# GELU as one ScalarE function, and a second tile's dots among the first tile's V rows

## The edit

- GELU becomes one ScalarE activation (`Gelu_apprx_tanh`), for the fetched dots and for the dense blocks. Of the three VectorE operations of a dense block one is left, the product with the gates; the halves go out of the share's scale factors, and the buffers `dense_inner` go.
- The gather order is a list. Behind V row 16 of tile 0, one U row of tile 1 is requested after every third, later after every second V row: 48 of tile 1's 128 U rows are requested before the last V row of tile 0.
- VectorE dots these 48 among the ranking of tiles 3 and 4. Tile 1's ranking (position 3) is cut: a first head pair before tile 3's ranking, a second between tiles 3 and 4, a third among the one-hots of tile 4, the rest later. Tile 1 has its own `best_kept`.
- The row-wise copy of tile 1's activations is turned before the V rows; tile 3's keys are turned at V row 62 (was 52), its gates built from V row 64 on (was 54). Tile 4's one-hots no longer have a dot each behind them, but one for four. The first dense block stands behind row 57 of tile 1 (was 40). The ring has 13 buffers up to request 182 (was 169).

```diff
-LATE_RING, EARLY_ROWS = 8, 169
+LATE_RING, EARLY_ROWS = 8, 182
-FIRST_ROW, LAST_ROW, LATE_TURN = 40, 508, 200
+FIRST_ROW, LAST_ROW, LATE_TURN = 57, 508, 200
+FIRST_TURN, FIRST_BUILD = 62, 64
...
+def row_requests():
+
+    order = [(0, 0, k) for k in range(SLOTS)]
+    mixed = 0
+    for k in range(SLOTS):
+        order.append((0, 1, k))
+        if 16 <= k < 64 and k % 3 == 0 or k >= 64 and k % 2 == 1:
+            order.append((1, 0, mixed))
+            mixed += 1
+    order += [(1, 0, k) for k in range(mixed, SLOTS)] + [(1, 1, k) for k in range(SLOTS)]
+    return order + [(2, phase, k) for phase in range(2) for k in range(SLOTS)]
...
-                def tanh(i, h):
-                    cubed = m.cube[:, h * HALF:(h + 1) * HALF]
-                    eng.wait_ge(cube_ready, 2 * i + h + 1)
-                    eng.activation(cubed, cubed, ACT.Tanh, scale=0.7978845608028654).then_inc(tanh_ready, 1)
+                def gelu(i, h):
+                    at = slice(h * HALF, (h + 1) * HALF)
+                    eng.wait_ge(used_v, rows_used(REQUEST_OF[i, 0, (h + 1) * HALF - 1])[0])
+                    eng.activation(m.cube[:, at], m.acts[:, at], ACT.Gelu_apprx_tanh).then_inc(gelu_ready, 1)
...
                 def keep_block(b):
...
-                    eng.activation(m.dense_acts[b % 2], acts, ACT.Copy).then_inc(acts_kept, 1)
-                    eng.activation(m.dense_inner[b % 2], acts.rearrange("p (d t) -> p d t", d=ND), ACT.Square, scale=0.044715 ** 0.5).then_inc(
+                    eng.activation(m.dense_acts[b % 2], m.ps[:, 6 + u % 2, 0:NT], ACT.Gelu_apprx_tanh).then_inc(
                         unit_kept.sem, unit_kept.one("unit", u))
...
-                def gate_acts(b):
-
-                    eng.wait_ge(act_tanh, b + 1)
-                    eng.wait_ge(acts_gated, b + 1)
-                    acts = m.dense_acts[b % 2].rearrange("p (d t) -> p d t", d=ND)
-                    eng.scalar_tensor_tensor(acts, m.dense_inner[b % 2], 1.0, acts, ALU.add, ALU.mult).then_inc(acts_ready, 1)
-
                 def dense_block(b):
-                    if b > 0:
-                        gate_acts(b - 1)
-                    acts, inner = m.dense_acts[b % 2], m.dense_inner[b % 2]
-                    eng.wait_ge(acts_kept, b + 1)
                     eng.wait_ge(*unit_kept("unit", block_unit(b)))
-                    eng.scalar_tensor_tensor(inner, inner, 1.0, acts.rearrange("p (d t) -> p d t", d=ND), ALU.add, ALU.mult).then_inc(inner_ready, 1)
-                    eng.wait_ge(inner_ready, b + 1)
                     if b % GROUP == 0:
                         eng.wait_ge(gates_loaded[b // GROUP % 2], 16 * (b // GROUP // 2 + 1))
-                    acts = acts.rearrange("p (c t) -> p c t", c=CHUNKS)
-                    eng.tensor_tensor(acts, acts, gate_part(b), ALU.mult).then_inc(acts_gated, 1)
+                    acts = m.dense_acts[b % 2].rearrange("p (c t) -> p c t", c=CHUNKS)
+                    eng.tensor_tensor(acts, acts, gate_part(b), ALU.mult).then_inc(acts_ready, 1)
...
-                rank(1, 0, 4)
+                PAIRS_STEPS = RANK_STEPS - SHARE_STEPS
+                rank(3, 0, 4)
                 weigh(0, 1)
-                rank(1, 4, RANK_STEPS)
+                rank(3, 4, HEAD_PAIR_STEPS)
                 for i in range(RANK_STEPS):
-                    rank(2, i, i + 1)
-                    if i >= 8 and i % 2 == 0 and i < 8 + 2 * SUBS:
-                        onehots(0, (i - 8) // 2)
-                rank(3, 0, HEAD_PAIR_STEPS)
-                for k in range(SLOTS):
+                    rank(1, i, i + 1)
+                    if i % 5 == 3 and i // 5 < 16:
+                        dot(1, i // 5)
+                rank(3, HEAD_PAIR_STEPS, 2 * HEAD_PAIR_STEPS)
+                for b in range(SUBS):
+                    rank(2, b * PAIRS_STEPS // SUBS, (b + 1) * PAIRS_STEPS // SUBS)
+                    onehots(0, b)
+                    dot(1, 16 + b)
+                rank(2, PAIRS_STEPS, RANK_STEPS)
+                for b in range(SUBS):
+                    onehots(1, b)
+                    rank(3, 2 * HEAD_PAIR_STEPS + b * HEAD_PAIR_STEPS // SUBS, 2 * HEAD_PAIR_STEPS + (b + 1) * HEAD_PAIR_STEPS // SUBS)
+                    if b % 4 == 3:
+                        dot(1, 48 + b // 4)
+                for k in range(56, SLOTS):
                     dot(1, k)
-                    if k < SUBS:
-                        onehots(1, k)
-                    if k == 6:
+                    if k == 58:
                         eng.wait_ge(used_t, SLOTS)
                         residual(0, sum_in_banks(4))
...
```

More of the change, by code:

```diff
@@ L1546, in rank_step @@
     h, k = 2 * (i // HEAD_PAIR_STEPS), i % HEAD_PAIR_STEPS
+    best = m.best_kept if t == 1 else m.best
     if h == HEADS:
@@ L1549, in rank_step @@
         if k == 0:
-            eng.tensor_tensor(m.shifted, m.best, m.best[:, :, 0:1].broadcast_to((P, HEADS, TOPK)), ALU.subtract).then_inc(
+            eng.tensor_tensor(m.shifted, best, best[:, :, 0:1].broadcast_to((P, HEADS, TOPK)), ALU.subtract).then_inc(
                 sems.best_shifted, 1)
@@ L1591, in rank_step @@
         for c in range(2):
-            o.mark(top16_step(eng, k - 1, m.best[:, h + c, :], m.pos[:, h + c, :], m.cand[:, c, :], m.scratch[:, c * 256:(c + 1) * 256]))
+            o.mark(top16_step(eng, k - 1, best[:, h + c, :], m.pos[:, h + c, :], m.cand[:, c, :], m.scratch[:, c * 256:(c + 1) * 256]))
     elif k == 6:
@@ L1625, in turn_unit @@
 def turn_unit(d):
-    return d * (1 + SUBS + ROW_UNITS)
+    return ROW_UNITS + d * (1 + SUBS)
 def build_unit(d, b):
@@ L1637, in row_unit, with by_tensor, ring_place @@
 def row_unit(t, b):
-    return (1 + SUBS if t == 1 else 2 * (1 + SUBS) + ROW_UNITS + BLOCKS_BEFORE_TURN) + b
+    return (0 if t == 1 else ROW_UNITS + 2 * (1 + SUBS) + BLOCKS_BEFORE_TURN) + b
 def block_unit(b):
     return 2 * (1 + SUBS) + ROW_UNITS + b + (ROW_UNITS if b >= BLOCKS_BEFORE_TURN else 0)
+def row_requests():
[8 more added lines that the diff above has]
+    return order + [(2, phase, k) for phase in range(2) for k in range(SLOTS)]
+REQUESTS = row_requests()
+REQUEST_OF = {r: j for j, r in enumerate(REQUESTS)}
+def by_tensor(j):
+    return REQUESTS[j][:2] == (0, 1)
+def ring_place(j):
+    if j < EARLY_ROWS:
+        return j % RING, j // RING, j - RING if j >= RING else None
+    i = j - EARLY_ROWS
+    return i % LATE_RING, EARLY_ROWS // RING + i // LATE_RING, j - LATE_RING if i >= LATE_RING else EARLY_ROWS - RING + i
 class RankSemaphores:
@@ L1655, in rows_used @@
 def rows_used(j):
-    by_t = min(max(j + 1 - SLOTS, 0), SLOTS)
+    by_t = sum(by_tensor(i) for i in range(j + 1))
     return j + 1 - by_t, by_t
[L1663 to L1668, removed]
 def stage_experts(nc, m, l):
@@ L1681, in stage_experts @@
     SHARES_BEHIND = {3: 96, 4: 88}
-    EARLY_BUILD = {54 + 2 * b: b for b in range(SUBS)}
+    EARLY_BUILD = {FIRST_BUILD + 2 * b: b for b in range(SUBS)}
     BLOCK_BEHIND = {r: [b for b in range(NKEY) if block_behind(b) == r] for r in range(4 * SLOTS)}
@@ L1702, in stage_experts @@
         first_turned, diags_ready = sem("first_h_turned"), sem("weight_diagonals_ready")
-        cube_ready, tanh_ready, gelu_steps, weights_ready = sem("cube_ready"), sem("tanh_ready"), sem("gelu_steps"), sem("weights_ready")
+        gelu_ready, weights_ready = sem("gelu_ready"), sem("weights_ready")
         tokens_stored, sums = sem("tokens_stored"), sem("residual_steps")
@@ L1708, in stage_experts @@
         u_loaded, v_loaded = [sem(f"table_u_loaded{k}") for k in range(TABLE_U)], [sem(f"table_v_loaded{k}") for k in range(TABLE_V)]
-        acts_kept, inner_ready, acts_gated, act_tanh, acts_ready, v_used = (sem(f"dense_{n}") for n in (
-            "acts_kept", "inner_ready", "acts_gated", "tanh_ready", "acts_ready", "block_added"))
+        acts_ready, v_used = sem("dense_acts_ready"), sem("dense_block_added")
         def place_of(j):
@@ L1760, in load_gates @@
                     if g >= 2:
-                        eng.wait_ge(acts_gated, GROUP * (g - 1))
+                        eng.wait_ge(acts_ready, GROUP * (g - 1))
                     to = m.gate_group[g % 2].rearrange("p (c x) -> p c x", c=CHUNKS)
@@ L1829, in _ @@
                 rstd(0)
-                for i in range(len(FETCHED)):
-                    for phase, table in enumerate((m.inp["peer_u"], m.inp["peer_v"])):
-                        for k in range(SLOTS):
[L1833 to L1852, removed]
@@ new lines, in _ @@
+                for j, (i, phase, k) in enumerate(REQUESTS):
+                    table = m.inp["peer_v"] if phase else m.inp["peer_u"]
+                    if phase == 0 and k % (2 * TOPK) == 0:
+                        eng.wait_ge(sems.experts_ready, HEADS // 2 * i + k // (2 * TOPK) + 1)
+                    if j in ADD_BEFORE:
+                        add_output(ADD_BEFORE[j])
+                    if j in RSTD_BEFORE:
+                        rstd(RSTD_BEFORE[j])
```

(101 more changed lines are left out.)

## What the kernel has to compute

```python
g = jax.nn.softmax(best, axis=-1).astype(x.dtype)
act = jax.nn.gelu(jnp.einsum('nhkd,nd->nhk', U[idx], x))
return jnp.einsum('nhk,nhkd->nd', g * act, V[idx])
```

## Where the time went without the edit

| what | value |
|---|---|
| time, median of 3 | 4896.74 us (4895.52 to 4900.41) |
| profiled execution: time, span | 4902.44 us, 4900.6 us |
| busy: PE, DVE, ACT, POOL | 4319.5, 3534.7, 1158.6, 2105.7 us |
| row gathers | 1,536 requests, 805.40 MB (0.524 MB each) |
| all traffic | 1,280.08 MB, mean 261 GB/s |

### One profiled run, no edit

The page is one execution under the profiler, slowest core; times in us unless marked ns, Lnnn a source line. Parts: engine busy times, 40 slices in busy tenths (PEclk is TensorE's granted clock), DMA queues, the critical chain, the costliest instruction groups (busy, mean ns, idle before and its releaser), DMA issues. The chain is left out here.

```text
span 4900.6 us, 51932 instructions
## 1 busy us (share of the span) xinstructions
PE 4319.5 (88%) x17506; PEld 2775.0 (57%) x17506; DVE 3534.7 (72%) x7391; ACT 1158.6 (24%) x2886; POOL 2105.7 (43%) x1842
## 2 busy tenths in 40 slices
PE   8989969999848989999979898899996598899998
PEld 3368847544445555655544786565454465555655
DVE  6947665896587898777730676669956788977777
ACT  2112252214551111111110223422254411111111
POOL 0013240764345556665510233326643365566654
PEclk9999969999959999999989998799997799999999
DMA  8700011997689999999931000049976899999998
GB/s 304 240 18 2 1 54 61 337 400 275 241 289 365 408 363 390 407 408 403 405 142 40 6 1 20 35 148 385 368 271 242 303 397 392 365 404 401 407 407 342
DMA packets 390559, 1280.08 MB, mean 261 GB/s; under 512 B 39693, under 2 KB 79749, under 8 KB 387479
## 3 DMA queue, kind: packets, MB, share of 16 engines
q0 software_dynamic: 221184, 805.40, 43.3%
q1 hardware_dynamic: 169112, 471.36, 25.5%
HBM read 1235.01 MB, written 38.99 MB: 260 GB/s over the span
## 5 line engine op out<-in xcount | busy, mean ns | idle before, releaser
L1851 POOL DMA_INDIRECT z<-in_peer_v,experts x768 | 885.3, 1153 | 732.1 <-DVE w L2315 371.8
L1851 POOL DMA_INDIRECT z<-in_peer_u,experts x768 | 883.6, 1151 | 729.4 <-DVE state L2283 451.9
L2202 PE MATMUL ps<-hT,z 128*128 128x256 f32 x4096 | 930.1, 380 | 49.4 <-DMA z<-in_peer_ut 48.9
L2202 PEld LDWEIGHTS ps<-hT,z 128*128 128x128 f32 x4096 | 780.9, 191 | 264.3 <-issue 169.5
L2212 PE MATMUL ps<-w 128*128 128x512 f32 x1360 | 644.7, 618 | 113.2 <-DVE w L2348 112.8
L2315 DVE SCALAR_TENSOR_TENSOR w<-z,state,w 128x1024 f32<-128x1024 f32 x508 | 651.0, 1281 | 76.3 <-DMA z<-in_peer_v,experts 54.7
L2283 DVE CUSTOM_DVE_ANT_0 z<-z,o 128x1024 f32<-128x1024 f32 x512 | 611.6, 1219 | 82.6 <-DMA z<-in_peer_u,experts 81.0
L2212 PEld LDWEIGHTS ps<-w 128*128 128x128 f32 x1360 | 257.2, 196 | 414.6 <-issue 258.2
L2221 PE MATMUL ps<-z,o 128*128 128x512 f32 x1024 | 454.8, 597 | 17.5 <-ACT o L2006 17.5
L1992 ACT ACTIVATE w<-ps 128x256 f32<-128x256 f32 x256 | 98.1, 383 | 1511.5 <-PE ps L2202 1511.5
L2212 PE MATMUL ps<-z,w 128*128 128x512 f32 x688 | 327.7, 621 | 66.0 <-DVE w L2348 64.4
(11 more groups left out here) (450 smaller groups left out, 6288.3 us busy)
## 6 DMA issues: line engine op xcount, KB each, us to landing
z<-in_peer_ut SPq DMA_DIRECT2D x256, 512.0 KB, 8.4
w<-in_peer_v SPq DMA_DIRECT2D x170, 512.0 KB, 7.4
z<-in_peer_v SPq DMA_DIRECT2D x86, 512.0 KB, 7.3
gate<-in_w_mod SPq DMA_DIRECT2D x80, 512.0 KB, 4.8
w<-in_w_in SPq DMA_DIRECT2D x10, 2048.0 KB, 10.3
dense_gates<-w SPq DMA_DIRECT2D x8, 2048.0 KB, 9.7
dense_gates<-z SPq DMA_DIRECT2D x8, 2048.0 KB, 10.0
w<-dense_gates SPq DMA_DIRECT2D x16, 1024.0 KB, 18.5
```

The lines of the kernel that those rows point to most:

```text
L1851: eng.indirect_dma_start(slot, None, at_layer_rows(table), bass.IndirectOffsetOnAxis(ap=m.experts[:, i % 2, k:k + 1], axis=0)).then_inc(lo ...
L2202: mm = eng.matmul(to[:, 0:NT], m.table_u[b % TABLE_U][:, c, :], m.hT[:, c, D0:TOK], start=(c == 0), stop=(c == KC - 1))
```

## Expected

The prediction took the long last part of the expert stage to be set mostly by transfers. 42 us a layer, 84 in all, and a few from the last block gave 4897 - 87 = 4810 us, range 4765 to 4875.

## On the chip

Change in run time: -1.7%.

The change makes the kernel faster: 4812.41 us (median of 4, 4809.04 to 4813.66) against 4896.13 us for the kernel before beside it, a ratio of 0.9827 with a 95% interval of 0.981 to 0.9844, or 84 us. The profiled execution of after took 4809.04 us, its span is 4806.9 us.

The account below looks back on a forecast made before the run.

Parts of the forecast that it names:

- 17 gathered rows a layer that leave the part bound by transfers: Expert stage, behind the first dense product: 17 rows, 8.9 MB, fewer to move at 409 GB/s, 22 us a layer.
- the lighter VectorE: Dense blocks: two of three VectorE operations go, eight slices rise from 394 to 407 GB/s; 31 us shorter, counted as 20.
- a few for the last block: End of the dense part: a shorter last block gives a few us beyond the 84 in all.
- 48 dots and a head pair, 79 us, nearly in place: Stretch before the dense blocks: idle VectorE absorbs the moved work; first dense product at 1,472 us, give or take 20.
- The feared way to the other side: Shared request queue and buffers: late VectorE dots hold TensorE's rows, costing 60 us a layer, ending at 4933; slower: 0.11.

## Review

### Why the prediction was right, and what in it was wrong

**The number was right by luck: two errors of 28 us cancelled.** Forecast: 4810 us (4765 to 4875); measured: 4812.41. It was made of 44 us for 17 gathered rows a layer that leave the part bound by transfers, 40 us for the lighter VectorE, and a few for the last block. With GELU as one ScalarE function alone the kernel takes 4828.53 us, 68 us less than before; with the moved rows and the split ranking alone it takes 4913.22, 17 us more. On top of the new GELU the rows are worth 16 us, not 44.

**The main cause of the gain is the new GELU, and more by a wait that it removes than by a load.** The old GELU made VectorE, which runs in order, stand at the dense blocks until TensorE had made the block and ScalarE copied it: 115 us in layer 0's dense part, 160 with the rows moved as well. While it stands it uses no gathered row, so no ring buffer comes free and transfers fall: to 343 GB/s before, to 290 with the rows moved, over 40 us at about 1,800 us. With the new GELU it waits 1.7 us for blocks in the same stretch, and transfers stay at 402 to 410 from 1,515 to 1,915 us. With the rows moved, the old GELU in place of the new one costs 101 us. With two VectorE operations put back behind each block, results unread, the kernel took 4823.88 us, only 11 us more than after. With such a wait for the new block put back alone, and the product that TensorE needs one block late, it took 4856.06; with the late product and no wait, 4810.68, so the wait costs 45 us by itself. The remaining 45 of the 101 us came only with the old GELU as a whole, and no run says what in it they are.

**The step that failed for GELU: its gain was put down to VectorE's load and counted at 20 us a layer.** The prediction counted the transfer rate that the busy VectorE was thought to cost. The rate was the right thing to count: a sum over eight slices of the page (394 GB/s raised to 407 over 980 us) had said 31 us a layer. It was cut to 20 without a row to show for it; the dense part became 31 and 29 us shorter with GELU alone, and the last block and the starts gave the few us more. The reason given for the lost rate, VectorE's load of 45 of 50 us, was wrong: with the load put back the transfers run at 410 GB/s with VectorE busy 39.96 of 40 us. The 115.5 us of waiting for ScalarE stood in the rows read before the forecast and was read over.

**The step that failed for the rows: 8.9 MB out of the bound part were priced at 22 us a layer.** In the changed kernel that part is bound mostly by transfers: with an eighth of the V table's columns not fetched, 8.4 MB a layer, the kernel took 4781.23 us, 31 less than after, and the dense part became 16 and 17 us shorter. With the old GELU it was not bound by transfers throughout: taking the rows out left the dense part at 997 us (995 before), while its mean rate fell from 393 to 383 GB/s. With the new one the rows shorten it from 963.5 to 949.4 us, 14 and not 22. By an estimate from the windows some 6 of the missing 8 stand at its start: from 1,475 to 1,515 us after moves 302 GB/s where the kernel with GELU alone moves 364, 62 GB/s x 40 us = 2.5 MB.

**VectorE was to take 48 dots and a head pair, 79 us, nearly in place ahead of the dense blocks: held within the 20 us allowed.** The first dense product came at 1,471.92 us, before at 1,472.60. (The head pair was counted at about 20 us; in the trace of before it takes 16, from 1,328.6 to 1,344.2 us.) But counted from the first V row of tile 0 the way there is 402.3 and 399.8 us long in the two layers, with GELU alone 397.9 and 397.6; it gives back 2 to 4 us a layer. Nor is the work quite in place: in layer 0 the V rows of tile 0 start over 290 us (1,069.6 to 1,359.2), with GELU alone over 251 (1,071.7 to 1,322.8), and the shorter way from the last of them to the first dense product (113 us, with GELU alone 147) gives nearly all of that back.

**The feared way to the other side shows at most in small.** The prediction had named VectorE late with its dots, holding back TensorE's rows, at 60 us a layer. In layer 0 of after TensorE waits 7.8 us for V rows of tile 0, with GELU alone not at all, and the way is the 2 to 4 us a layer longer; that late dots are the reason is not shown. The moved rows were a loss only with the old GELU, where VectorE's wait for blocks grew from 115 to 160 us.

### What to carry to other kernels

Where an in-order engine serves both a stream (here gathered rows) and a chain through other engines, look first at its idle time in front of the chain's operations: such a wait stopped the stream here, and it cost 45 us where the busy time saved cost 11. Price bytes moved out of a part only after checking that transfers bind it in its every stretch; a part that merely looks saturated at its end may be held by a wait at its start. And two changes that come together are worth running apart: one of these alone was a loss.

### What the runs showed of the hardware that I had not expected

- ScalarE loads a function table when Exp and the GELU function take turns. Lines view of ACT in the kernel after (count, busy us, ns each):

```profile
L1941 ACT ACT_TABLE_LOAD x6 | 7.7, 1283 | 0.1
L2003 ACT ACT_TABLE_LOAD x6 | 7.7, 1283 | 46.1 <-PE ps L2213 46.0
...
L1946 ACT ACT_TABLE_LOAD x2 | 2.6, 1283 | 0.0
```

  The kernel before, with Exp, Tanh, Square and Copy, has one such load in all; after has 16, of 1.283 us each, 21 us of ScalarE in a kernel where it is busy 21% of the span. The Trainium skill, "ScalarE activation tables: per-element evaluation and per-set limits", section "What a function is on this engine", puts two functions of different sets one load of 1283 ns apart; the trace agrees to the nanosecond.

- A ring of eight buffers of 0.524 MB kept transfers at 405 to 410 GB/s from 1,555 to 1,915 us in the kernel with two VectorE operations put back behind each block, through stretches in which VectorE, which frees the buffers, had 0.04 us idle in 40; with the old GELU and the rows moved, the same ring fell to 295 GB/s from 1,715 to 1,755 us, a stretch in which that engine stood 3.69 us at one block.
